# The first two units behind five norms, from plain products to the seven-product form

## The diff under test

At five borders (`l0_ffn2`, `l1_ffn1`, `gm_u`, `l1_xq`, `l1_ffn2`) both first units go in seven-product form, still on `xg`. The three products whose activation side is raw run first, for both units, as the blocks of `xg` come (`border_units`). `border_spread` makes the activation sums pair by pair, and `first_out` sums the seven products and multiplies the norm's factor on. GpSimd prepares the two border units and the first unit behind them, then waits until the normed activations are spread before it prepares the next. The last residual's squares are added ahead of the next block's sum, at all outputs. The first two units of `l0_ffn1` and `l0_xq` stay plain.

```diff
+def border_units(c, pe, name, k):
+    S, mm = c.S, c.nc.tensor.matmul
+    n0, q0 = PLAN[name]
+    z, g = FAST_Z[name + "_in"], FAST_G[name + "_in"]
+    v = 8 * GAINED.index(k)
+    xt = c.mem[:, :, :].rearrange("p a b -> p (a b)").rearrange("p (s k t) -> p s k t", s=4, k=4)
+    weights = [c.ring[:, (n0 + u) % UNITS, :].rearrange("p (k j i n) -> p k j i n", k=4, j=2, i=2) for u in range(2)]
+    sums = [prep_tile(c, z + u) for u in range(2)]
+    for u in range(2):
+        c.wait_loaded(pe, n0 + u)
+        pe.wait_ge(S["fw_ready"], 4 * (z + u) + 4)
+    for b in range(BANKS):
+        c.wait_read(pe, q0 - BANKS + b)
+    for b in range(4):
+        pe.wait_ge(S["xg_ready"], v + 2 * b + 2)
+        for u in range(2):
+            w, s = weights[u], sums[u]
+            bank = fast_bank(c, g + u, 0)
+            mm(bank[:, 0:P], w[:, b, 0, 0, :], c.xg[:, 2 * b, 0:P], start=b == 0, stop=b == 3, skip_group_check=True)
+            mm(bank[:, P:2 * P], w[:, b, 1, 0, :], c.xg[:, 2 * b + 1, 0:P], start=False, stop=b == 3,
+               skip_group_check=True)
+            mm(bank[:, 3 * P:4 * P], s[2][:, b, :], c.xg[:, 2 * b + 1, P:T], start=False, stop=b == 3,
+               skip_group_check=True)
+    rms_tensor(c, pe, NK[k])
+    for u in range(2):
+        w, s = weights[u], sums[u]
+        banks = [fast_bank(c, g + u, i) for i in range(2)]
+        for part in (range(3), range(3, 4)):
+            for b in part:
+                if u == 0:
+                    pe.wait_ge(S["xg_spread"], 12 * BORDERS.index(name) + 3 * b + 3)
+                ins = mm(banks[0][:, 2 * P:3 * P], s[1][:, b, :], xt[:, 2, b, :], start=False, stop=b == 3,
+                         skip_group_check=True)
...
+        ins.then_inc(S[f"unit_done{(n0 + u) % UNITS}"], 1)
+    pe.wait_ge(S["xn_ready"], 8 * NK[k] + 8)
...
 def norm_units(c, pe, name, k):
+    if name in BORDERS:
+        border_units(c, pe, name, k)
+        return
...
+def border_spread(c, dve, name, k, b):
+    S, v = c.S, c.nc.vector
+    count = 12 * BORDERS.index(name) + 3 * b
+    x = c.xg[:, 2 * b:2 * b + 2, :].rearrange("p j (h t) -> p j h t", h=2)
+    xt = c.mem[:, :, :].rearrange("p a b -> p (a b)").rearrange("p (s k t) -> p s k t", s=4, k=4)[:, :, b, :]
+    dve.wait_ge(S["xg_ready"], 8 * GAINED.index(k) + 2 * b + 2)
+    v.tensor_tensor(xt[:, 0:2], x[:, :, 1, :], x[:, 0, :, :], ALU.subtract).then_inc(S["xg_spread"], 1)
+    dve.wait_ge(S["xg_spread"], count + 1)
+    v.tensor_tensor(xt[:, 2], x[:, 1, 1, :], xt[:, 0], ALU.subtract).then_inc(S["xg_spread"], 1)
+    dve.wait_ge(S["xg_spread"], count + 2)
+    v.tensor_tensor(xt[:, 3], x[:, 1, 0, :], xt[:, 2], ALU.subtract).then_inc(S["xg_spread"], 1)
+
+def first_out(c, dve, name, u, out, ch):
+    if name not in BORDERS:
+        rescaled(c, dve, name, u, out)
+        return
+    n0, q0 = PLAN[name]
+    g = FAST_G[name + "_in"] + u
+    flat = out.rearrange("p m t -> p (m t)")
+    fast_sum(c, dve, g, flat, lambda: c.wait_done(dve, n0 + u), ch)
+    dve.wait_ge(c.S["fast_read"], g + 1)
+    rstd = c.rstd[:, 0:T].rearrange("p (a t) -> p a t", a=1).to_broadcast([P, 2, T])
+    c.read(c.nc.vector.tensor_tensor(out, out, rstd, ALU.mult), q0 + u)
...
+BORDERS = ["l0_ffn2", "l1_ffn1", "gm_u", "l1_xq", "l1_ffn2"]
...
@@ fast_tensor (the seven-product units of a feed-forward)
     for u in range(plain, 2 * FFI):
         z = FAST_Z[name] + u - plain
-        pe.wait_ge(S["fw_ready"], 4 * z + 4)
+        c.wait_loaded(pe, n0 + u)
+        if name not in BORDERS or u != plain + 1:
+            pe.wait_ge(S["fw_ready"], 4 * z + 4)
         free(g)
...
@@ fast_vector
-            rescaled(c, dve, name, 0, gate.rearrange("p (m t) -> p m t", m=2))
-            rescaled(c, dve, name, 1, up.rearrange("p (m t) -> p m t", m=2))
+            first_out(c, dve, name, 0, gate.rearrange("p (m t) -> p m t", m=2), ch)
+            first_out(c, dve, name, 1, up.rearrange("p (m t) -> p m t", m=2), ch)
...
@@ fast_residual
     for b in range(4):
         out = c.t1[:, b % 2, :]
-        if b and end:
+        if b:
             add_squares(c, dve, NK[AFTER[name]], b - 1)
+            if AFTER[name] in BORDER_OF:
+                border_spread(c, dve, BORDER_OF[AFTER[name]], AFTER[name], b - 1)
         fast_sum(c, dve, g + b, out, lambda: complete(b), ch)
...
@@ GpSimd's program
-            prepare_weights(c, pool, "l0_ffn2")
...
+            prepare_weights(c, pool, "l0_ffn2_in")
+            prepare_weights(c, pool, "l0_ffn2", slice(0, 1))
+            pool.wait_ge(S["spread"], spread_count(2) + 4)
+            prepare_weights(c, pool, "l0_ffn2", slice(1, None))
...
```

More of the change, by code:

```diff
@@ L294, in first_two_units @@
                 mm.then_inc(c.S[f"unit_done{(n + u) % UNITS}"], 1)
+def border_units(c, pe, name, k):
[31 more added lines that the diff above has]
+                         skip_group_check=True)
+            if b == 3:
+                ins.then_inc(S["fast_bank0"], 1)
+            for b in part:
+                mm(banks[1][:, 0:P], s[0][:, b, :], xt[:, 0, b, :], start=b == 0, stop=b == 3, skip_group_check=True)
+            for b in part:
+                mm(banks[1][:, P:2 * P], w[:, b, 0, 1, :], xt[:, 1, b, :], start=False, stop=b == 3,
+                   skip_group_check=True)
+            for b in part:
+                ins = mm(banks[1][:, 2 * P:3 * P], w[:, b, 1, 1, :], xt[:, 3, b, :], start=False, stop=b == 3,
+                         skip_group_check=True)
+        ins.then_inc(S[f"unit_done{(n0 + u) % UNITS}"], 1)
+    pe.wait_ge(S["xn_ready"], 8 * NK[k] + 8)
@@ L565 @@
 FAST = ["b2_ffn", "l0_ffn1", "l0_ffn2", "l1_ffn1", "l1_ffn2"]
-FAST_ORDER = ["b1_fast", "b2_in", "mem_k", "b2_ffn", "mem_v", "l0_ffn1", "l0_x", "l0_ffn2", "l1_ffn1", "gm", "l1_x", "l1_ffn2"]
+BORDERS = ["l0_ffn2", "l1_ffn1", "gm_u", "l1_xq", "l1_ffn2"]
+FAST_ORDER = ["b1_fast", "b2_in", "mem_k", "b2_ffn", "mem_v", "l0_ffn1", "l0_x", "l0_ffn2_in", "l0_ffn2",
+              "l1_ffn1_in", "l1_ffn1", "gm_u_in", "gm", "l1_xq_in", "l1_x", "l1_ffn2_in", "l1_ffn2"]
 PREPS = 3
@@ L585, in fast_counts @@
             start, units, outs = PLAN["gm_v"][0], 22, 18
+        elif name[-3:] == "_in":
+            start, units, outs = PLAN[name[:-3]][0], 2, 2
         elif name in ("l0_x", "l1_x"):
@@ L673, in fast_base, with border_of @@
         return 2 * (g % 2)
+    name = border_of(g)
+    if name:
+        return (PLAN[name][1] + 2 * parity(g)) % BANKS
     return 4 + 2 * parity(g)
 def parity(g):
-    return (g - FAST_G["l0_ffn1"]) % 2 if g >= FAST_G["l0_ffn1"] else g % 2
+    if g < FAST_G["l0_ffn1"]:
+        return g % 2
+    return (g - max(first for first in FAST_G.values() if first <= g)) % 2
+def border_of(g):
+    for name in BORDERS:
+        if 0 <= g - FAST_G[name + "_in"] < 2:
+            return name
+    return None
 def fast_bank(c, g, b):
@@ L739, in free @@
     def free(g):
-        if g >= 2:
+        if g >= 2 and not (name in BORDERS and g == FAST_G[name]):
             pe.wait_ge(S["fast_read"], g - 1)
@@ L744, in fast_tensor, with operands @@
         z = FAST_Z[name] + u - plain
-        pe.wait_ge(S["fw_ready"], 4 * z + 4)
+        c.wait_loaded(pe, n0 + u)
+        if name not in BORDERS or u != plain + 1:
+            pe.wait_ge(S["fw_ready"], 4 * z + 4)
         free(g)
+        def operands():
+            if u == plain:
+                pe.wait_ge(S["spread"], spread_count(f) + 4)
+            pe.wait_ge(S["fw_ready"], 4 * z + 4)
         fast_products(c, pe, n0 + u, z, range(4),
                       lambda k, j, t: x[:, 2 * k + j, t * P:t * P + P], lambda k, m: xt[:, m, k, :],
-                      g, True, True, (lambda: pe.wait_ge(S["spread"], spread_count(f) + 4)) if u == plain else None)\
+                      g, True, True, operands)\
             .then_inc(S[f"unit_done{(n0 + u) % UNITS}"], 1)
@@ L786, in copy_first, with border_copies @@
     c.nc.scalar.activation(first_product(c, g), fast_bank(c, g, 0)[:, 0:P], ACT.Copy).then_inc(c.S["fast_p1"], 1)
+def border_copies(c, act, name):
+    if name in BORDERS:
+        for u in range(2):
+            copy_first(c, act, FAST_G[name + "_in"] + u)
 def fast_scalar(c, act, name, f):
@@ L799, in fast_scalar @@
         if i == 0:
+            border_copies(c, act, name)
             c.wait_read(act, q0)
@@ L921, in complete @@
             c.wait_done(dve, PLAN[name][0] + 3 * FFI - 1)
-    end = AFTER[name] in ("l0_mix", "final")
     for b in range(4):
         out = c.t1[:, b % 2, :]
-        if b and end:
+        if b:
             add_squares(c, dve, NK[AFTER[name]], b - 1)
+            if AFTER[name] in BORDER_OF:
+                border_spread(c, dve, BORDER_OF[AFTER[name]], AFTER[name], b - 1)
         fast_sum(c, dve, g + b, out, lambda: complete(b), ch)
@@ L933, in fast_residual @@
             .then_inc(S["h_ready"], 1)
-        if b and not end:
-            add_squares(c, dve, NK[AFTER[name]], b - 1)
     if AFTER[name] == "final":
@@ L940, in fast_residual @@
```

(48 more changed lines are left out.)

## The computation

```python
def rms_norm_3(x, g):
    x32 = x.astype(jnp.float32)
    y = x32 * lax.rsqrt(jnp.mean(x32 * x32, axis=-1, keepdims=True) + RMS_EPS)
    return (y * g.astype(jnp.float32)).astype(x.dtype)

def swiglu_ffn(h, w_in, w_out):
    gate, up = jnp.split(h @ w_in, 2, axis=-1)
    return (jax.nn.silu(gate) * up) @ w_out

    for i in range(DEPTH_3):
        x = x + 0.5 * swiglu_ffn(rms_norm_3(x, ffn1_norm[i]), ffn1_w_in[i], ffn1_w_out[i])
        h = rms_norm_3(x, mix_norm[i])
        ...
        x = x + y                       # y: rwkv time mix (i = 0), gmlp chunk mix (i = 1)
        x = x + memory_cross_attention(rms_norm_3(x, xattn_norm[i]), mem_k, mem_v, xattn_wq[i], xattn_wo[i])
        x = x + 0.5 * swiglu_ffn(rms_norm_3(x, ffn2_norm[i]), ffn2_w_in[i], ffn2_w_out[i])
    return rms_norm_3(x, final_norm)
```

## The kernel as it stood

| | |
|---|---|
| time, median of 3 runs | 1994.35 us (1993.26 to 1995.11) |
| time of the profiled execution | 1993.57 us |
| span of the profiled execution | 1991.6 us |
| TensorE (PE) busy | 1974.8 us, 99% of the span |
| VectorE (DVE) busy | 1134.8 us, 57% |
| GpSimd (POOL) busy | 1141.3 us, 57% |
| ScalarE (ACT) busy | 418.3 us, 21% |
| PE's share of the chain that ended last | 96% |

### Profiler output for the unedited kernel

The page is one execution under the profiler, slowest core; times in us unless marked ns, Lnnn a source line. Parts: engine busy times, 40 slices in busy tenths (PEclk is TensorE's granted clock), DMA queues, the critical chain, the costliest instruction groups (busy, mean ns, idle before and its releaser), DMA issues.

```text
span 1991.6 us, 40682 instructions
## 1 busy us (share of the span) xinstructions
PE 1974.8 (99%) x17430; PEld 1885.5 (95%) x17430; DVE 1134.8 (57%) x1979; ACT 418.3 (21%) x896; POOL 1141.3 (57%) x868
## 2 busy tenths in 40 slices
PE   9999999999999999999999999999999999999998
PEld 8998898999999999978889999999999999999998
DVE  7866164666437772528765567527761463556742
ACT  1353022233203000143322200011001321220011
POOL 1720132688876888100005488877887777548884
PEclk9999999999999999999999999999999999999999
DMA  7463443444444444523004344444444544434441
GB/s 305 157 182 143 150 174 137 169 170 167 168 157 166 170 169 168 196 89 128 4 25 148 116 168 168 167 166 169 170 170 169 199 161 148 149 127 170 169 169 66
DMA packets 44508, 306.93 MB, mean 154 GB/s; under 512 B 5368, under 2 KB 5624, under 8 KB 8624
## 3 DMA queue, kind: packets, MB, share of 16 engines
q1 hardware_dynamic: 40896, 290.20, 41.1%
q0 software_dynamic: 2144, 7.58, 1.4%
q10 hardware_dynamic: 1296, 6.62, 0.8%
HBM read 301.75 MB, written 2.62 MB: 153 GB/s over the span
## 4 chain that ended last, share of the span: by engine, by line
PE 96%; DVE 1%; DMA 1%; issue 0%; ACT 0%; SPq 0%; DVEq 0%
PE ps L711 66%; PE ps L256 12%; PE ps L318 5%; PE ps L276 3%; DMA sb_ring<-stream 1%; PE ps L2017 1%; PE ps L336 1%; PE ps L291 1%; PE ps L2676 1%; PE ps L2668 1%; PE ps L2662 1%; PE ps L1992 1%; PE ps L468 0%; PE ps L1083 0%; PE ps L2684 0%
## 5 line engine op out<-in xcount | busy, mean ns | idle before, releaser
L711 PE MATMUL ps<-sb_work,sb_ring 128*128 128x128 f32 x4128 | 496.2, 275 | 0.3 <-DVE sb_work L2318 0.3
L711 PEld LDWEIGHTS ps<-sb_work,sb_ring 128*128 128x128 f32 x4128 | 478.2, 192 | 1.0 <-issue 0.5
L658 POOL TENSOR_TENSOR sb_table<-sb_ring 128x512 f32<-128x512 f32 x137 | 176.8, 1290 | 273.1 <-PE ps L711 180.9
L711 PE MATMUL ps<-sb_work,sb_table 128*128 128x128 f32 x2336 | 295.9, 275 | 0.1
L661 POOL TENSOR_TENSOR sb_ring<-sb_ring 128x512 f32<-128x512 f32 x212 | 292.4, 1379 | 0.0
L711 PEld LDWEIGHTS ps<-sb_work,sb_table 128*128 128x128 f32 x2336 | 278.0, 192 | 0.2 <-DVE sb_work L866 0.2
L658 POOL TENSOR_TENSOR sb_pad<-sb_ring 128x512 f32<-128x512 f32 x66 | 85.2, 1292 | 201.5 <-issue 95.4
L711 PE MATMUL ps<-sb_xn,sb_ring 128*128 128x128 f32 x1600 | 195.1, 275 | 0.0
L660 POOL TENSOR_TENSOR sb_table<-sb_table,sb_ring 128x512 f32<-128x512 f32 x137 | 188.9, 1379 | 10.7
L711 PEld LDWEIGHTS ps<-sb_xn,sb_ring 128*128 128x128 f32 x1600 | 187.5, 192 | 0.6
L663 POOL TENSOR_TENSOR sb_table<-sb_ring,sb_table 128x512 f32<-128x512 f32 x137 | 184.2, 1344 | 0.0
(11 more groups left out here) (503 smaller groups left out, 3128.7 us busy)
## 6 DMA issues: line engine op xcount, KB each, us to landing
sb_ring<-stream SPq DMA_DIRECT2D x274, 1024.0 KB, 4.8
sb_table<-decay ACTq DMA_DIRECT2D x2, 768.0 KB, 20.3
bias_rows<-sb_relg POOLq DMA_DIRECT2D x1, 1536.0 KB, 35.4
sb_con<-consts ACTq DMA_DIRECT2D x1, 1216.0 KB, 10.1
sb_table<-lora POOLq DMA_DIRECT2D x1, 1152.0 KB, 6.4
sb_h<-x SPq DMA_DIRECT2D x4, 256.0 KB, 5.0
sb_ring<-stream SPq DMA_DIRECT2D x4, 256.0 KB, 5.2
sb_work<-gates ACTq DMA_DIRECT2D x1, 1024.0 KB, 14.7
```

The lines of the kernel that those rows point to most:

```text
L658: v.tensor_tensor(s[0], a[1][0], a[1][1], ALU.add).then_inc(S["fw_ready"], 1)
L711: ins = mm(c.ps[:, 5, 0:P] if apart else fast_bank(c, g, b)[:, i * P:i * P + P], *(sides[::-1] if token_major else sides), start=first and ...
```

## On the chip

Change in run time: +1.2%.

The changed kernel takes 2018.49 us (2017.69 to 2019.25, 4 runs) against 1994.26 us (1993.26 to 1995.11, 4 runs): ratio 1.0124, 95% interval 1.0111 to 1.0136. It is 24.2 us slower.

A forecast was written before the change was run, and what follows sets the result against it. TensorE was taken to bound the kernel, running without a gap where the change acts. Terms: 3 x 1.7 + 2 x 1 - 0.9 = +6 us, rounded down a little for overlapping stalls, giving 2000 us, range 1989 to 2005.

The forecast's parts named there:

- Each border saves 1.32 us of products if nothing waits.: All five borders: two seven-product units at 6.25 us replace plain ones at 6.91 us, saving 6.6 us in all.
- the third main unit waits near 3 us: Three feed-forward borders: first main unit's sum ends about 14 us after the spread, banks needed at about 11 us.
- 1.7 us net: Each of three feed-forward borders: a stall near 3 us, more than the 1.32 us saved; counted as 3 x 1.7.
- block 2's spread delays the last block's sum: Two borders behind the attention output: with late weights, perhaps another 1 to 2 us each; counted as 2 x 1.
- the second border unit's weights come late: Same two borders: GpSimd's preparation late; with block 2's spread, perhaps another 1 to 2 us each.
- The gmlp border breaks even: Border `gm_u`: saving and waits about cancel, so no term in the sum.
- the attention border keeps 0.9 us: Border `l1_xq`: some 0.9 us of the saving stays, counted as - 0.9.
- The rival: VectorE's extra work hides, engines collide less, stalls under 0.3 us, about 1989 us; chance 0.24 of faster by over 0.2%.

## Review

### Why the prediction was wrong

The direction was right and the size was not: 2000 us was forecast, within 1989 to 2005, and 2018.49 us measured.

TensorE lost time at two waits that the kernel before did not have, and they weigh about the same: some 16 us at the two borders behind the attention output (`l0_ffn2`, `l1_ffn2`), and some 16 us at the three feed-forward borders (the same two and `l1_ffn1`). The forecast missed most at the first, by some 7 us at each of its borders, against some 2 us at each of the three.

**Main cause of the miss.** At the two borders behind the attention output VectorE cannot keep up with TensorE. The new spread (the activation sums of the border units) stands between one block's residual and the next block's sum, and its steps and GpSimd's weight sums hold each other up, so a block takes VectorE 9.1 to 9.3 us where TensorE makes one in 6.25. The lag adds up over the blocks; TensorE waits 5.7 us for the last activations and then runs at half clock, some 8 us a border. With GpSimd's sums there (and two at `l1_ffn1`) shrunk to one element, the kernel took 1998.18 us: blocks followed at 5.95 and 6.26 us, the stall was gone, and the two borders lost 3.8 us each instead of 12.0 and 11.5. With the spread put behind the next residual and GpSimd's sums kept, it took 2007.33 us: blocks followed at 6.87 and 6.66 us, 1.05 plus 0.55 us of stall were left, and the borders lost 5.9 and 6.0 us. So the order showed no cost without the collisions, and the collisions cost about 2 us of the 8 without the order.

**The other half** is the third main unit of the three feed-forwards (the third seven-product unit behind the two border units), which waits 3.2 to 3.3 us for VectorE to read the first one's banks and then also runs at half clock: `l1_ffn1` lost 3.9 us where its products save 1.3, so 5.2 us. With the sum of the first main unit put ahead of the gate's steps on VectorE, and nothing else changed, the kernel took 2006.21 us, 13.4 us above before instead of 24.2. Added up, 3 x 5.2 us and the 8.2 + 7.7 us that shrinking GpSimd's sums gave back at the other two make 31.5 us. Less 3 x 1.3 + 0.9 + 0.6 = 5.4 us of products saved, that is 26.1 us, against 25.9 us in the traces. With the two borders behind the attention output plain again and that sum ahead of the gate at `l1_ffn1`, the kernel took 1991.28 us, 1.5 us below before.

Point by point:

- *Each border saves 1.32 us of products if nothing waits.* Right: with GpSimd's sums shrunk, `l1_ffn1` gained 1.2 us.
- *VectorE must sum two more units at about 3 us each and run the gate against GpSimd, so the third main unit waits near 3 us.* Right in mechanism and size: 3.19 to 3.31 us at all three. But the forecast counted 1.7 us net for such a border, and `l1_ffn1` lost 3.9: TensorE's clock was low behind the stall, and that term was missing, 2.2 us at each of three borders.
- *At the two borders behind the attention output, block 2's spread delays the last block's sum, and the second border unit's weights come late: perhaps another 1 to 2 us each.* This is the step that failed; the forecast's sum counted 1 us each. The weights were not late: at `l0_ffn2` the second unit's were done at 1125.7 us, and PE started the border at 1126.55 us without a wait. The spread's delay was named, but counted once, for block 2; it is a loop over the blocks, each 2.9 to 3.0 us too long, and two rounds of it brought 5.7 us of stall and 2 to 2.5 us of half clock, 8 us instead of 1 to 2.
- *The gmlp border breaks even, the attention border keeps 0.9 us.* Nearly: they gained 0.9 and 0.6 us.
- *The rival, that VectorE's work hides and the time is 1989 us,* fell: the engines collided as they do in the steady state, 1.64 us a gate step.

The clock term came on top of both stalls. The granted clock was 1.00 before them, and over the first four microseconds behind them 0.50 (after 5.7 us) and 0.57 (after 3.3 us), so a stall of 3.3 us cost about 5 and one of 5.7 us about 8. That the direction came out right rests on the third main unit's stall, which was foreseen.

### What to carry to other kernels

Where an engine off the critical path serves blocks that come at a fixed pace, add up its work per block with the collisions that the profile shows in the steady state, and compare it with that pace: what is over it adds up block by block. Put work that the next block does not need behind the work that it does, and where a helper engine waits for the other to answer, put independent work into that gap. Saved products of 1.3 us a border are worth little against a stall of 3.3 us, which cost another 2 us in the slower clock behind it.

### What the runs showed of the hardware

Beside GpSimd's weight sums (1.27 us each when nothing is in their way) even a small step of VectorE with both inputs in SBUF took about as long as one of them: the spread's 128-element step takes 0.29 us with GpSimd idle and 1.23 to 1.37 us beside it, and GpSimd's own instructions grew to some 1.7 us, while a sum that reads PSUM kept its 0.42 us. The Trainium skill, "SBUF — State Buffer", section "SBUF: two separate sides", says that the port pair the two engines share is an exclusive lock held for the whole instruction, for VectorE instructions with two SBUF inputs beside GpSimd instructions that read SBUF; the runs agree, with the 0.29 and 1.23 to 1.37 us above. A spread of three small steps paid this three times: 4.2 us a block, against 1.0 us where GpSimd's sums were shrunk.

TensorE's granted clock was low behind idle times of 3.2 to 5.7 us (0.50 to 0.64 over the first four microseconds) and stayed at 1.00 behind one of 1.05 us. The slow stretch behind the same 3.31 us at `l1_ffn1` differed between executions: in the changed kernel the clock was 0.57 over the first four microseconds and 1.00 over the next four, and the border lost 3.9 us; with the spread put behind the next residual at the two borders behind the attention output it was 0.50 and then 0.76, and the border lost 5.0 us.
